# Ten more norms summed on GpSimd in f32, with one matmul with ones each

## The chip, the cores and the metric

The kernel runs on the 8 NeuronCores of one Trainium2 chip, as one program without communication between cores: each core takes one prompt sequence (2048 tokens) and 16 of the 128 sample sequences (64 tokens). The time is the device time of the slowest core, in microseconds (us). The engines of a core are TensorE (PE in the profile; PEld is its weight load), VectorE (DVE), ScalarE (ACT), GpSimd (POOL) and SyncE (SP), which only issues transfers here.

## The reference

Two layers, each a token mixer, a feed-forward with a short causal convolution, and a gated per-layer embedding (PLE); the first mixer is recurrent (RG-LRU), the second a chunked gating (gMLP). Seven kinds of RMS norm stand between them. What matters here is the norm, and where it stands:

```python
def rmsnorm(x, g):
    xf = x.astype(jnp.float32)
    y = xf * lax.rsqrt(jnp.mean(xf * xf, axis=-1, keepdims=True) + EPS)
    return (y * g.astype(jnp.float32)).astype(x.dtype)

for i in range(DEPTH):
    xn = rmsnorm(h, norm_mix[i])        # recurrent layer (i = 0): "nm0"
    ...
    y, tail = conv_ffn(rmsnorm(h, norm_ffn[i]), ...)     # first feed-forward: "nf0"
    ...
    gate = jax.nn.sigmoid(rmsnorm(h, norm_ple[i]) @ ple_w_gate[i])
    h = h + gate * (p[i] @ ple_w_proj[i])
out = rmsnorm(h, norm_final)            # "nfin"
```

## The kernel before

The residual stream `H` stays in SBUF for the whole program, in f32 and transposed: 8 chunks of 128 channels on the partitions, 2112 tokens along the free axis. The tokens are cut into six tiles of 352 (`TILES`; the sixth holds 288 prompt and 64 sample tokens). The final norms and the last embedding use seven tiles (`FTILES`): five of 352, then 224 and 128. All matmuls are in bf16.

A norm of a tile (`norm`) needs the sum of squares over 1024 channels, that is over 8 chunks and 128 partitions. It has two forms. In the plain form, each of the 8 chunks is squared into bf16 and TensorE sums all eight with a matrix of ones (value 1/1024): 8 matmuls into one PSUM bank. The squares go to ACT, or alternately to ACT and POOL (`["act", "pool"] * 4`). In the other form, chosen where `sqs` is a pair (offset, number of f32 slots), ACT squares all 8 chunks in f32 into 4 slots, POOL adds them up one after the other in f32, the last addition writes bf16, and one matmul with ones sums over the partitions. Behind either form ACT takes logarithm and exponential (the reciprocal root), and DVE scales the 8 chunks. The core of the second form is:

```python
at = [0] + [1 + (c - 1) % (nf - 1) for c in range(1, KC)]
for c in range(KC):
    act(fv[at[c]], hv(c, c0, n), AF.Square)
    if 0 < c < KC - 1:
        tt(fv[0], fv[0], fv[at[c]], ALU.add, eng="pool")
tt(total, fv[0], fv[at[KC - 1]], ALU.add, eng="pool")
mm(ps, onesD.all(), total, True, True)
```

Slot 0 holds the running total, slots 1 to 3 take the other squares in turn, so the square of chunk 4 goes where that of chunk 1 was. The slots lie in the tile's own output buffer, which is 4 x 352 x 4 bytes. The second form is already used by the norms of the gMLP (`nm1`), of the second feed-forward (`nf1`) and by most of the embeddings (`np0`, `np1`).

Recurrent layer (`for ti in range(6)`): for each tile come the projection (`xb_group`), a convolution as four matmuls with diagonal matrices (`conv_group`), the output of the tile two before (`out_group`), the two recurrence gates (`ri_group`, tanh on ACT) and the gate of the tile before (`gate_group`, gelu on ACT). Exponentials (`exp_step`), square roots (`sqrt_step`) and the scan (`chain_step`) follow on ACT, POOL and DVE. The norm of the next tile (`lru_norm`) runs in the background. ACT's functions lie in different tables, so they are held in phases by order hints: the norm's logarithm waits for the exponentials (`phase("exp")`), and the square roots wait for both. The seven PSUM banks `B7` go round among all these groups. POOL also does two 3-column copies a chunk, which hand the convolution its past.

First feed-forward: the norms of tiles 2 to 5 (`xn2` to `xn5`), the scan of the last recurrent tile (`lru_tail`, with two small copies a chunk of its last state into `OH`) and its output (`lru_out`) run in the background of the first weight slice. At tile 3 of that slice, SP stores `OH` and then loads `st_fc`, the convolution's past of the sample tokens, which tile 5 needs.

Final norms: after the embedding of a tile, `final(ti)` goes into a second background queue, with the stores behind it.

The order of the instructions is not that of the code: `Prog.order` lists all operations with a cost, a due time and their predecessors, and places them engine by engine by a planner's own clock. Every changed operation can therefore move its neighbours. On the chip each engine works through its list in order and waits by semaphores.

The helpers record all operations, so the profile's lines are those of the helpers: L531 is `act` (ACT), L542 `tt`, L558 `ts`, L567 `stt`, L572 and L574 `cp` (ACT and others), L583 `mm`, L597 and L601 the issue of loads and stores, L1013 the scan.

## Time and profile before

| what | us |
|---|---|
| runs of the kernel before | 1719.86, 1987.65, 2009.15 |
| median of these | 1987.65 |
| the profiled execution: its time | 1719.86 |
| its span, core 7, first to last instruction | 1716.6 |
| spans of the eight cores | 1709.9 to 1716.6 |
| PE busy | 1645.4 |
| DVE busy | 1258.0 |
| ACT busy | 945.9 |
| POOL busy | 578.6 |

The span is that of the profiled execution on the slowest core; the rest of its time lies around the span. Busy times count an instruction's whole duration. A long matmul run is told best by its number of matmuls in a stretch, since matmuls overlap. "Granted clock" is the share of TensorE's full 2.4 GHz that the chip granted. A wait is put down to the engine or transfer whose signal came last.

### The profile page before, as it was taken

The page shows a single profiled execution, that of the slowest core. Times are in us where ns is not written, and L with a number is a line of the kernel's source. Part 1 is how long each engine was busy: PE and PEld are TensorE (multiplying, and loading weights), DVE is VectorE, ACT ScalarE, POOL GpSimd, SP SyncE. Part 2 cuts the span into 40 slices and gives each one's busy share as a digit, 9 for nine tenths or more (in the row PEclk, how much of TensorE's full clock was granted, in tenths as well). Part 3 has the DMA queues.
Part 4 walks back from the last instruction along what each step waited for, and adds up shares of the span by engine and source line. Part 5 has one row for each costly group of instructions (what it writes and reads, how often), then busy time and mean ns, then how long its engine had stood idle before and what let it go on. Part 6 is the DMA issues. An engine that isn't in the chain of part 4 may idle for free.

```text
span 1716.6 us, 35680 instructions; the slowest of 8 cores (1709.9 to 1716.6 us)
## 1 busy us (share of the span) xinstructions
PE 1645.4 (96%) x10895; PEld 1051.8 (61%) x10895; DVE 1258.0 (73%) x2646; ACT 945.9 (55%) x1901; POOL 578.6 (34%) x1054
## 2 busy tenths in 40 slices
PE   5899999989999999999999999899999999999996
PEld 3566666556666666666555556566666666666654
DVE  4776696977777676777757777887776767777786
ACT  4877779644434444456655443874444444555756
POOL 1144454322111111136774443822111111254543
PEclk9999999999999999999999999999999999999998
DMA  8710040074221212120076000134340404001112
GB/s 163 174 51 2 2 80 1 4 143 73 36 40 28 47 30 46 19 45 1 11 135 112 1 1 4 33 56 87 59 75 1 74 1 75 2 5 39 39 49 102
DMA packets 24218, 83.49 MB, mean 49 GB/s; under 512 B 1888, under 2 KB 15520, under 8 KB 18272
## 3 DMA queue, kind: packets, MB, share of 16 engines
q0 software_dynamic: 9712, 59.16, 20.1%
q1 hardware_dynamic: 13344, 20.84, 3.6%
q8 instruction: 92, 1.51, 0.4%
q10 hardware_dynamic: 976, 1.21, 0.2%
q14 instruction: 94, 0.77, 0.2%
HBM read 130.33 MB, written 10.03 MB: 82 GB/s over the span
## 4 chain that ended last, share of the span: by engine, by line
PE 82%; DVE 5%; ACT 4%; issue 4%; DMA 3%; POOL 2%; DVEq 0%; ACTq 0%; POOLq 0%; SPq 0%
PE PS L583 82%; DVE SB L567 3%; ACT SB L531 2%; POOL SB L542 1%; ACT L531 1%; DVE SB L542 1%; DMA SB<-xT 1%; DMA SB<-st_fc 1%; DMA SB<-lru_w_x 1%; ACT SB L572 0%; ACT PS L531 0%; DMA SB<-lru_w_x_in 0%; DVE SB L574 0%; POOL SB L574 0%; DVEq L293 0%
## 5 line engine op out<-in xcount | busy, mean ns | idle before, releaser
L583 PE MATMUL PS<-SB 128*128 128x352 bf16 (+7 forms) x10895 | 1645.4, 313 | 63.3 <-ACT SB L531 26.9
L583 PEld LDWEIGHTS PS<-SB 128*128 128x128 bf16 x10895 | 1051.8, 98 | 656.7 <-issue 103.3
L567 DVE SCALAR_TENSOR_TENSOR SB<-SB 128x352 f32<-128x352 f32 (+2 forms) x700 | 389.9, 576 | 223.2 <-ACT SB L572 194.6
L542 DVE TENSOR_TENSOR SB<-SB,PS 128x352 f32<-128x352 f32 (+3 forms) x968 | 462.6, 512 | 57.0 <-PE PS L583 39.3
L542 POOL TENSOR_TENSOR SB<-SB 128x352 f32<-128x352 f32 (+9 forms) x422 | 380.2, 914 | 314.6 <-DVE SB L567 120.6
L531 ACT ACTIVATE SB<-SB 128x352 f32<-128x352 f32 (+5 forms) x670 | 321.4, 505 | 232.3 <-DVE SB L567 139.8
L531 ACT ACTIVATE SB<-PS,SB 128x352 f32<-128x352 f32 (+1 forms) x432 | 256.9, 614 | 342.4 <-PE PS L583 326.9
L574 POOL COPY SB<-SB 128x2 f32<-128x2 f32 (+2 forms) x456 | 142.1, 317 | 633.7 <-ACT SB L572 469.6
L567 DVE SCALAR_TENSOR_TENSOR SB<-SB,PS 128x352 bf16<-128x352 f32 (+6 forms) x448 | 223.3, 548 | 92.1 <-ACT PS L531 50.3
L531 ACT ACTIVATE SB<-PS 128x352 f32<-128x352 f32 (+8 forms) x234 | 107.7, 472 | 116.0 <-PE PS L583 87.3
L572 ACT ACTIVATE SB<-PS 128x352 f32<-128x352 f32 (+2 forms) x376 | 152.8, 420 | 23.5 <-PE PS L583 8.6
L531 ACT ACT_TABLE_LOAD x103 | 132.1, 1283 | 46.3 <-PE PS L583 35.2
L542 DVE TENSOR_TENSOR SB<-SB 128x352 f32<-128x352 f32 (+9 forms) x187 | 98.7, 553 | 13.4 <-ACT SB L531 7.7
L1013 DVE TENSOR_TENSOR_SCAN SB<-SB 128x352 f32<-128x352 f32 x48 | 46.9, 978 | 4.0 <-DVE SB L542 0.5
L567 DVE SCALAR_TENSOR_TENSOR SB<-PS,SB 128x384 f32<-128x384 f32 (+2 forms) x56 | 28.8, 528 | 21.6 <-PE PS L583 19.8
L1383 DVE BATCH_NORM_STATS2 SB<-SB 128x6 f32<-128x512 f32 (+1 forms) x34 | 23.3, 686 | 8.8 <-ACT SB L531 8.4
L558 DVE TENSOR_SCALAR SB<-SB 128x1024 bf16<-128x1024 f32 (+3 forms) x30 | 20.2, 683 | 11.9 <-POOL SB L542 11.3
L597 POOL DMA_DIRECT2D SB<-ffn_w_up x24 | 13.2, 550 | 34.8 <-PE PS L583 31.9
L531 ACT ACTIVATE PS<-PS,SB 128x352 f32<-128x352 f32 (+5 forms) x43 | 22.4, 521 | 1.7 <-DVE SB L556 0.7
L531 ACT ACTIVATE PS<-PS 128x352 f32<-128x352 f32 (+5 forms) x43 | 19.1, 444 | 2.5
L597 POOL DMA_DIRECT2D SB<-ffn_w_down x12 | 6.5, 541 | 36.8 <-PE PS L583 29.9
L577 POOL MEMSET SB<- 128x2 f32 x48 | 4.5, 98 | 41.1 <-DVE SB L567 39.4
(28 smaller groups left out, 73.0 us busy)
## 6 DMA issues: line engine op xcount, KB each, us to landing
SB<-ffn_w_up POOLq DMA_DIRECT2D x24, 1024.0 KB, 11.5
SB<-ffn_w_down POOLq DMA_DIRECT2D x12, 1024.0 KB, 9.7
SB<-xT SPq DMA_DIRECT2D x10, 704.0 KB, 9.4
yT<-SB SPq DMA_DIRECT2D x10, 704.0 KB, 3.3
SB<-ple_w_gate POOLq DMA_DIRECT2D x2, 2048.0 KB, 18.5
...
SB<-lru_w_x_in POOLq DMA_DIRECT2D x4, 512.0 KB, 10.2
...
```

The lines of the kernel that those rows point to most:

```text
L531: return emit("act", lambda e: e.activation(out=out.ap, in_=in_.ap, func=func, **kw), R=rr, W=[out], cost=c, table=TABLES.get(func), order ...
L542: emit(eng, lambda e: e.tensor_tensor(out=out.ap, in0=a.ap, in1=b.ap, op=op), R=[a, b], W=[out], cost=c)
L558: emit(eng, lambda e: e.tensor_scalar(out=out.ap, in0=a.ap, scalar1=s1a, scalar2=s2a, op0=op0, op1=op1), R=rr, W=[out], cost=c)
L567: emit("dve", lambda e: e.scalar_tensor_tensor(out=out.ap, in0=a.ap, scalar=sa, in1=b.ap, op0=op0, op1=op1), R=rr, W=[out], cost=c)
L572: emit("act", lambda e: e.activation(out=out.ap, in_=in_.ap, func=AF.Copy), R=[in_], W=[out], cost=0.1 + 0.00095 * n)
L574: emit(eng, lambda e: e.tensor_copy(out=out.ap, in_=in_.ap), R=[in_], W=[out], cost=ew_cost(eng, out, in_))
L577: emit(eng, lambda e: e.memset(out.ap, val), W=[out], cost=0.1)
L583: emit("pe", lambda e: e.matmul(ps.ap, lhsT=lhsT.ap, rhs=rhs.ap, start=start, stop=stop), R=[lhsT, rhs], W=[ps], cost=max(0.05, 0.000427 * ...
L597: emit(eng, lambda e: e.dma_start(out=out.ap, in_=in_), R=[] if after is None else [after], W=[out], dma=True, key=key, cost=0.9 if eng == ...
L1013: emit("dve", lambda e: e.tensor_tensor_scan(out=m.ap, data0=a.ap, data1=b.ap, initial=ini.ap, op0=ALU.mult, op1=ALU.add), R=[a, b, ini], ...
L1383: emit("dve", lambda e, so=so, si=si: e.bn_stats(out=so.ap, in_=si.ap), R=[si], W=[so], cost=0.69)
```

## The change

Ten norms get the second form, where they had the first with squares on ACT and POOL alternately: the recurrent norms of tiles 3, 4 and 5 (`lru_norm`, `ti > 2`), those of the first feed-forward of tiles 3, 4 and 5 (`xn3` to `xn5`), and the final norms of tiles 0 to 3 (`j < -1`, with `j = ti - 5`). For each of them ACT now does 8 squares into f32 (4 into bf16 before), POOL 7 additions (4 squares before), and TensorE one matmul (8 before). Nothing else is edited.

```diff
@@ lru_norm
-            return norm(c0, n, "nm0", [xn.v(c, (0, n)) for c in range(KC)], None, sqeng,
+            return norm(c0, n, "nm0", [xn.v(c, (0, n)) for c in range(KC)], (xn.off, 4) if ti > 2 else None, sqeng,
                         order=(lambda: phase("exp")) if phased else None, done=lambda op: keep("rstd", op))
@@ background of the first feed-forward
         bg.append(("xn2", xn_norm("nf0", 2, None, ["act", "pool"] * 4, False)))
-        bg.append(("xn3", xn_norm("nf0", 3, None, ["act", "pool"] * 4, False)))
+        bg.append(("xn3", xn_norm("nf0", 3)))
         bg.append(("tail", lru_tail()))
-        bg.append(("xn4", xn_norm("nf0", 4, None, ["act", "pool"] * 4, False)))
+        bg.append(("xn4", xn_norm("nf0", 4)))
         bg.append(("out", lru_out()))
-        bg.append(("xn5", xn_norm("nf0", 5, None, ["act", "pool"] * 4, False)))
+        bg.append(("xn5", xn_norm("nf0", 5)))
@@ final
-            return norm(c0, n, "nfin", outs, [x.v(c, (x0, x0 + n)) for c in range(KC)],
+            return norm(c0, n, "nfin", outs, (x.off, 4) if j < -1 else [x.v(c, (x0, x0 + n)) for c in range(KC)],
                         "act" if last else ["act", "pool"] * 4, after=put, banks=BF5 if j < 0 else BF)
```

On TensorE the three stretches of 352-column matmuls become shorter; these rows are the whole difference there that is not a split of a row (the first stretch reaches through the recurrent layer, the second through the first feed-forward, the third through the second one):

```order
-L583 MATMUL PS<-SB 128x352 x1152
+L583 MATMUL PS<-SB 128x352 x1139
-L583 MATMUL PS<-SB 128x352 x8
-L583 MATMUL PS<-SB 128x352 x1640
+L583 MATMUL PS<-SB 128x352 x1619
-L583 MATMUL PS<-SB 128x352 x3905
+L583 MATMUL PS<-SB 128x352 x3877
```

That is 21, 21 and 28 matmuls fewer. On POOL, in the recurrent layer where tile 3 is projected and the norm of tile 4 is made, the passes are squares or additions (L542) and the 3-column copies of the convolution's past (L574), in the difference of before (-) and now (+):

```order
-L542 TENSOR_TENSOR SB<-SB 128x352 x2
-L574 COPY SB<-SB 128x3 x2
-L542 TENSOR_TENSOR SB<-SB 128x352 x2
-L574 COPY SB<-SB 128x3 x2
-L542 TENSOR_TENSOR SB<-SB 128x352
-L574 COPY SB<-SB 128x3 x2
+L542 TENSOR_TENSOR SB<-SB 128x352 x5
+L574 COPY SB<-SB 128x3
+L542 TENSOR_TENSOR SB<-SB 128x352
+L574 COPY SB<-SB 128x3
+L542 TENSOR_TENSOR SB<-SB 128x352
+L574 COPY SB<-SB 128x3 x2
```

Five additions now stand ahead of the first of these copies, and the seventh behind the second. On ACT, at the same place, `SB<-PS` of L531 is a gate's gelu, L572 the eviction of a projection, `SB<-PS,SB` that of a convolution, and `SB<-SB` a square or an exponential. Before:

```order
L531 ACTIVATE SB<-PS 128x352 x5
L531 ACTIVATE SB<-SB 128x352 x3
L572 ACTIVATE SB<-PS 128x352
L531 ACTIVATE SB<-SB 128x352
L531 ACTIVATE SB<-PS 128x352
L572 ACTIVATE SB<-PS 128x352
L531 ACTIVATE SB<-PS,SB 128x352
```

and now:

```order
L531 ACTIVATE SB<-PS 128x352 x6
L531 ACTIVATE SB<-SB 128x352 x4
L572 ACTIVATE SB<-PS 128x352
L531 ACTIVATE SB<-SB 128x352
L531 ACTIVATE SB<-PS 128x352
L531 ACTIVATE SB<-SB 128x352 x4
L531 ACTIVATE SB<-PS,SB 128x352
```

The eviction of the second projection (the second L572 of before) no longer stands among the squares: the sixth square, an exponential and the last two squares come first. On DVE, in the first feed-forward, L567 with `SB<-SB,PS` is the scaling of the norm of tile 4, L542 an accumulation out of PSUM, and the COPY rows are the first two of the sixteen copies into `OH`. Before:

```order
L567 SCALAR_TENSOR_TENSOR SB<-SB,PS 128x352 x8
L542 TENSOR_TENSOR SB<-SB,PS 128x352
L574 COPY SB<-SB 128x1
L542 TENSOR_TENSOR SB<-SB,PS 128x352
L574 COPY SB<-SB 128x16
```

and now:

```order
L567 SCALAR_TENSOR_TENSOR SB<-SB,PS 128x352 x4
L542 TENSOR_TENSOR SB<-SB,PS 128x352
L567 SCALAR_TENSOR_TENSOR SB<-SB,PS 128x352 x4
L542 TENSOR_TENSOR SB<-SB,PS 128x352 x3
L574 COPY SB<-SB 128x1
L574 COPY SB<-SB 128x16
```

Four accumulations stand between the start of that scaling and the second copy, where two stood before.

## Rows read from the trace of the kernel before

**Rows 1.** Spans and granted clock by core: the slowest.
```profile
core 7: 1716.6 us, clock 0.992
```

**Rows 2.** The page's first part: busy us, share of the span, instructions, by engine.
```profile
PE 1645.4 (96%) x10895; PEld 1051.8 (61%) x10895; DVE 1258.0 (73%) x2646; ACT 945.9 (55%) x1901; POOL 578.6 (34%) x1054
```

**Rows 3.** Busy time by stage: stretch, length, engines (instructions), granted clock, DMA share, GB/s.
```profile
40.00:280.00 240.00, 229.85 (x1529) 147.09 (x1530) 173.75 (x382) 193.58 (x384) 99.02 (x200) 0.99 0.26 57
280.00:370.00 90.00, 79.44 (x508) 49.25 (x506) 73.41 (x157) 59.65 (x103) 28.44 (x55) 0.97 0.27 53
370.00:740.00 370.00, 370.00 (x2486) 242.74 (x2485) 265.59 (x580) 150.48 (x325) 60.10 (x174) 1.00 0.25 45
...
1500.00:1650.00 150.00, 148.05 (x985) 95.28 (x983) 119.47 (x237) 93.20 (x187) 76.52 (x112) 1.00 0.11 34
1650.00:1717.00 67.00, 49.34 (x381) 34.15 (x381) 47.29 (x112) 40.15 (x82) 23.05 (x34) 0.92 0.21 75
```

**Rows 4.** Groups by form, 40 to 280 us: count | busy us, mean ns | idle, releasers.
```profile
L542 POOL TENSOR_TENSOR SB<-SB 128x352 f32<-128x352 f32 x40 | 32.1, 815 | 6.4 <-ACT SB L531 5.5 <-DVE SB L567 0.8
...
L542 POOL TENSOR_TENSOR SB<-SB 128x352 bf16<-128x352 f32 x32 | 27.0, 864 | 97.9 <-PE PS L583 92.8 <-DVE SB L542 2.7 <-DVE SB L574 2.2
```

**Rows 5.** Timeline, squares of tile 4's norm: start us, us, instruction, [idle before <-releaser].
```profile
123.66 1.26 ACT L531 ACTIVATE SB<-SB 128x352 bf16<-128x352 f32 x3
123.72 1.78 POOL L542 TENSOR_TENSOR SB<-SB 128x352 bf16<-128x352 f32 x2 [21.15 <-PE PS L583]
...
127.11 1.83 POOL L542 TENSOR_TENSOR SB<-SB 128x352 bf16<-128x352 f32 x2
```

**Rows 6.** Timeline of ACT, 137 to 149 us.
```profile
138.05 0.53 ACT L531 ACTIVATE PS<-PS,SB 128x352 f32<-128x352 f32 x1
...
139.47 0.46 ACT L531 ACTIVATE PS<-PS 128x352 f32<-128x352 f32 x1
...
142.55 2.80 ACT L531 ACTIVATE SB<-SB 128x352 f32<-128x352 f32 x7
145.37 1.28 ACT L531 ACT_TABLE_LOAD   x1
146.66 2.78 ACT L531 ACTIVATE SB<-PS,SB 128x352 f32<-128x352 f32 x6
```

**Rows 7.** Timeline of PE, 137 to 149 us.
```profile
146.32 0.46 PE L583 MATMUL PS<-SB 128*128 128x352 bf16 x2 [1.32 <-DVE SB L542]
147.36 1.95 PE L583 MATMUL PS<-SB 128*128 128x352 bf16 x11 [0.58 <-ACT SB L531]
```

**Rows 8.** Busy time in two recurrent tiles, from the squares to the tanh.
```profile
124.00:147.00 23.00, 21.46 (x143) 13.65 (x141) 9.79 (x19) 21.46 (x43) 16.54 (x36) 1.00 0.01 1
...
82.00:105.00 23.00, 22.18 (x148) 13.95 (x145) 13.84 (x26) 21.73 (x45) 17.53 (x38) 1.00 0.41 141
```

**Rows 9.** Chain that ended last, 338 to 372 us: start us, us, what.
```profile
346.51 0.34 SPq L601
...
347.02 18.45 DMA SB<-st_fc
```

**Rows 10.** Timeline of PE, 340 to 372 us.
```profile
366.27 6.00 PE L583 MATMUL PS<-SB 128*128 128x352 bf16 x21 [4.09 <-ACT SB L572]
```

**Rows 11.** Busy time by stage, 360 to 380 us (columns as in rows 3).
```profile
360.00:380.00 20.00, 15.91 (x89) 9.38 (x88) 12.42 (x32) 5.62 (x16) 4.99 (x21) 0.83 0.48 112
```

**Rows 12.** Timeline of DVE, 338 to 347 us: an accumulation out of PSUM.
```profile
338.46 0.52 DVE L542 TENSOR_TENSOR SB<-SB,PS 128x352 f32<-128x352 f32 x1
```

**Rows 13.** Timelines, 86.4 to 89.2 us, and DVE alone, 117.3 to 120 us.
```profile
86.49 2.54 DVE L567 SCALAR_TENSOR_TENSOR SB<-SB 128x352 f32<-128x352 f32 x3
86.58 2.07 POOL L542 TENSOR_TENSOR SB<-SB 128x352 bf16<-128x352 f32 x2
...
117.46 2.26 DVE L567 SCALAR_TENSOR_TENSOR SB<-SB 128x352 f32<-128x352 f32 x5
```

## The prediction

> **What bounds the kernel now.** I read the spans of the cores first, since the slowest core is the time. Core 7 ends last at 1716.6 us [rows 1], and its own execution took 1719.86 us, so 3.3 us lie around the span. All sums below are made against 1719.86. The median of the three runs shown is 1987.65 us; no row of this profile shows what the other two runs did in their extra 270 us, so the forecast is for an execution like the profiled one.
>
> Next the busy shares: TensorE (PE) 96%, VectorE (DVE) 73%, ScalarE (ACT) 55%, GpSimd (POOL) 34% [rows 2]. That is an average over stages, so I cut the span by stage. In the long middle stretches TensorE is never idle: 370.00 of 370.00 us with 2486 matmuls, which prices a 352-column matmul at 370.00/2486 = 0.149 us [rows 3]. The ten norms do not lie there. They lie in three other stretches: 40 to 280 us (recurrent layer, TensorE idle 10.2 us), 280 to 370 us (first slice of the first feed-forward, idle 10.6 us) and 1500 us to the end (idle 2.0 us up to 1650, then 17.7 us in the drain) [rows 3]. So for each norm the question is whether TensorE sets the pace where it stands.
>
> **The change, part by part.** Each of the ten norms loses 7 of its 8 sum matmuls: 70 x 0.149 = 10.4 us of TensorE work. Each gains 4 squares on ACT (8 instead of 4), and POOL does 7 additions in f32 instead of 4 squares, so 3 more. ACT squares run at 1.26 us for three, and eight-long runs at 2.80 us for seven, so 0.40 us each in a row [rows 5, 6]; four are 1.6 us. POOL's two-input passes cost 0.815 us (f32 out) and 0.864 us (bf16 out) in this stretch [rows 4]; three more are 2.6 us. The scaling by the reciprocal root and the stores behind it are the same, and no DMA is moved past another.
>
> *Where the sums become ready.* The additions form one chain, since each reads the running total. Today POOL starts at 123.72 and ends its last square of that tile at 127.11 + 1.83 = 128.9 us [rows 5]. Seven chained additions of 0.87 from about 124.2 end near 130.5, plus hops. Then ACT wants the sum for the logarithm only at 138.05 us [rows 6], because the exponentials of the tile before must go first. So 7 us of exponentials cover the longer chain; without that cover it would cost the 1.6 us by which it ends later. ACT squares five to eight now wait for POOL to free their slot, and behind them on ACT stand the evictions of the same tile, for which TensorE waits (seven banks). The last square needs the fourth addition, at about 124.2 + 4 x 0.87 = 127.7 us, against squares that end at about 126.6 today. The new ACT order puts an exponential and an eviction between the later squares, so I price this wait together with ACT's own load, next.
>
> *Recurrent layer, three norms.* From the squares to the first tanh, ACT is the busiest engine: 21.46 of 23 us in 124 to 147, 21.73 in 82 to 105 [rows 8]. The chain is exponentials, logarithm (138.05), root (139.47), seven square roots (142.55), a table load (145.37), then tanh at 146.66 us [rows 6], and that tanh is what frees the banks: TensorE stands still for 1.32 us before 146.32 and 0.58 us before 147.36 [rows 7]. So TensorE's 1.04 us (7 x 0.149) saved earlier in the tile are only waited out here, and what decides is ACT: 1.6 us more work against 23.00 - 21.46 = 1.5 us of idle. If all idle takes it, nothing changes (0); if none does, +1.6 us a tile; if ACT did not bind, -1.04. I take +0.8 a tile, the middle of the two ACT cases since part of today's idle is waiting for TensorE's results and cannot be filled. Three tiles: +2.4 us (bounds -3.1 and +4.8).
>
> *First feed-forward, three norms.* At 366.27 us TensorE has its longest stall there, 4.09 us [rows 10], and the chain through it is told by three pieces: 16 small copies of the recurrent state on DVE end just before SyncE issues at 346.51, the load of st_fc then takes 18.45 us from 347.02, and TensorE resumes [rows 9, 10]. SyncE's queue holds the store of the state ahead of that load, so the load hangs on those copies. Behind the stall TensorE runs its next 21 matmuls in 6.00 us, 0.286 each, twice 0.149 [rows 10]: the granted clock of 360 to 380 is 0.83 on average [rows 11], part of it at 1.2 instead of 2.4 GHz. The norm of tile 5 stands at about 350 us, after the load is issued: its 1.04 us only lengthen the stall, 0. The norms of tiles 3 and 4 stand ahead of the copies: -2.1 us. But the new DVE order puts two more accumulations of 0.52 us [rows 12] ahead of the second copy: +1.0 us. I take -1.0 us (bounds -2.1 if the accumulations fit into DVE's waits, and +1.0 if ACT and DVE, not TensorE, set the copies).
>
> *Final norms, four.* From 1500 to 1650 TensorE is busy 148.05 of 150 us, ACT 93.20 and POOL 76.52 [rows 3], so three norms could give 3.1 us. Two of POOL's extra additions in a row can hold a residual addition of the gated embedding, which runs on POOL too. I take -2.0 us (bounds -3.1 and 0). The fourth stands in the drain after 1650, where TensorE is busy only 49.34 of 67 us [rows 3]: 0 (bounds -1.04 and +1.6, ACT's four squares).
>
> *DVE beside POOL.* Three DVE passes with both tensors in SBUF take 2.54 us while POOL runs two passes of 2.07 us; five of the same shape take 2.26 us with POOL silent [rows 13]: 0.85 against 0.45 us. So a microsecond of POOL addition can cost DVE up to 0.47 us of such work. The Trainium skill (GPSIMD Engine Reference, Key points) says that POOL shares its SBUF interfaces with VectorE and contends with DVE instructions with two SBUF inputs; the trace agrees, 0.85 against 0.45. It speaks against this change: 30 more POOL passes of 0.864 are 26 us, at most 12 us of DVE time. In the recurrent tiles the additions fall where DVE is busy 9.79 of 23 us [rows 8], so it is covered; in the middle of 280 to 370 it is not (73.41 of 90 us [rows 3]): two norms there, 6 x 0.864 x 0.47 = 2.4 us, which I put into the upper end only.
>
> Sum: +2.4 - 1.0 - 2.0 + 0 = -0.6 us, so 1719.86 - 0.6 = **1719.3 us**.
>
> **The rivals.**
> *Every saved matmul counts.* TensorE is 96% busy [rows 2], and 10.4 us come off: 1709.5 us. Against it: the stalls of [rows 7, 10] are ended by ACT and a DMA, and take back at least the six norms in front of them. The Trainium skill (Perfetto Trace Analysis, Identifying the Most-Contended Engine) says to take the engine with the highest occupancy first, and warns that matmul busy share is no measure of TensorE's headroom; by its first half alone the time would be this rival's. Chance 0.1.
> *ACT and POOL hold the recurrent tiles.* One mechanism: a square waits in ACT's queue for its slot, and the eviction behind it frees its bank late. Price: up to the 1.6 us of squares plus the 1.1 us by which the last square is late (127.7 against 126.6), 2.7 a tile, 8.1 us for three, with -1.0 and -2.0 elsewhere: +5.1, 1725.0 us. With the 2.4 us of DVE contention 1727.4. It decides once the chain of additions runs at over 1.0 us a piece, since POOL's passes are seen at 2.07/2 = 1.04 us beside DVE [rows 13]. This one ends slower than before. Chance 0.25.
> *The change does not do what it says.* The orders show 21, 21 and 28 matmuls fewer, so this is excluded.
> The forecast, gains and losses that cancel within some microseconds: chance 0.65.
>
> **How the numbers follow.** A gain of 10.4 is 0.6% and the worst sum here 7.5 us, 0.4%. About 2% (34 us) is what a measurement of this kernel can tell from no change; no rival comes near it. Faster by over 2%: 0.01; within 2%: 0.96; slower by over 2%: 0.03, for a stall that grows long enough to pull the granted clock down in several tiles, as at 366 us. The range for 8 in 10 leaves out the full gain and the far end of the loss: 1711 to 1729 us. The likeliest case alone spans 1715 to 1724.
>
> **What would show it.** Right: TensorE busy time falls by about 10 us, its idle time rises by nearly as much; the stalls before the tanh (today 1.9 us at 146) are longer by 1 to 2 us in three tiles; the stall at the st_fc load is 4 to 6 us; ACT busy is up by about 16 us, POOL by about 26. Wrong: the first feed-forward slice begins earlier than today (then ACT did not bind), or by more than 5 us later (then the slots hold ACT); or DVE's two-input passes are longer and TensorE waits for DVE between 280 and 370; or the load of st_fc lands at another time than about 18 us after its issue.

## The result, and the profile after

The changed kernel takes 1728.51 us (median of its runs, 1725.98 to 1934.29), the kernel before 1720.78 us (median of as many runs on the same chip, 1718.20 to 2009.15). Both lists hold a few disturbed executions, and the comparison leaves these out: the ratio is **1.0049, with a 95% interval of 1.0036 to 1.0062**. That is 7.7 us more by the medians, 8.4 us by the ratio, so it is slower, by less than 2%. The forecast was 1719.3 us, a gain of 0.6; the time lies inside the range of 1711 to 1729 only because the range reached out to a rival.

The slowest core, the busy times and the stages, as in [rows 1 to 3] (stages: length, then PE, PEld, DVE, ACT, POOL busy with their instructions, granted clock, DMA share, GB/s):

```profile
core 2: 1728.5 us, clock 0.989
```

```profile
PE 1644.2 (95%) x10819; PEld 1045.9 (61%) x10825; DVE 1268.0 (73%) x2646; ACT 967.3 (56%) x1945; POOL 620.5 (36%) x1084
```

```profile
40.00:280.00 240.00, 220.32 (x1426) 136.43 (x1427) 177.05 (x378) 190.84 (x382) 107.05 (x196) 0.97 0.26 57
280.00:370.00 90.00, 81.10 (x523) 50.66 (x521) 72.94 (x144) 65.58 (x118) 44.46 (x69) 0.98 0.17 26
...
1500.00:1650.00 150.00, 146.89 (x976) 94.14 (x975) 120.16 (x233) 105.83 (x206) 84.84 (x118) 1.00 0.10 29
```

Against [rows 3] the first stage stands out. Between 40 and 280 us TensorE is idle for 19.7 us (10.2 before), does 103 matmuls fewer, of which only 21 were taken away there, and its granted clock is 0.97 on average (0.99 before). ACT, which the prediction made the limit there, is less busy than before, since the tiles are longer. The seventy matmuls are gone (10825 weight loads, 10895 before), but TensorE's busy time has fallen by only 1.2 us of the 10.4. What runs at the half clock counts double: at a mean granted clock of 0.989, core 2 lost 19.0 us of full-speed time (0.011 x 1728.5); before, at 0.992, core 7 lost 13.7 (0.008 x 1716.6) [rows 1]. That is 5.3 of the missing 9.2 us; the rest I cannot place.

Where does the loss arise? The norm of a tile is made while the tile ahead of it is projected, so the changed norms of tiles 3, 4 and 5 show in the first tanh of tiles 2, 3 and 4. I took the same points of the program (the first tanh of a tile, the first gelu of a slice, the end) on all eight cores and compared the medians: first tanh of tile 2 +2.7 us, of tile 3 +6.5, of tile 4 +8.7, end of the recurrent layer +8.8; start of the second slice of the first feed-forward +8.2; start of the last embeddings +7.7; end +7.8. So the three recurrent norms cost nearly 9 us, some 2.9 us a tile; the first feed-forward gives back 0.6, the final norms nothing (the 0.5 us between the second slice and the last embeddings, where nothing was changed, are the scatter of this reading).

One such tile in the changed kernel. POOL's additions for the norm of tile 4 (start, us, instruction, and in brackets the idle time ahead and what ended it), where [rows 5] has four squares:

```profile
130.89 0.94 POOL L542 TENSOR_TENSOR SB<-SB 128x352 f32<-128x352 f32 x1 [21.24 <-ACT SB L531]
132.03 0.97 POOL L542 TENSOR_TENSOR SB<-SB 128x352 f32<-128x352 f32 x1 [0.20 <-POOL SB L542]
...
136.69 0.93 POOL L542 TENSOR_TENSOR SB<-SB 128x352 f32<-128x352 f32 x1
137.56 0.19 POOL L574 COPY SB<-SB 128x3 bf16<-128x3 bf16 x1
138.13 0.93 POOL L542 TENSOR_TENSOR SB<-SB 128x352 bf16<-128x352 f32 x1 [0.38 <-POOL SB L574]
```

Each addition starts 1.14 to 1.18 us after the one ahead: 0.93 to 0.97 us of work and 0.20 us in which POOL waits for its own last result, which the next one reads. From the first start to the last end this takes 8.2 us (139.06 - 130.89); the squares of before took 5.2 (128.94 - 123.72). The 3-column copy at 137.56 hands the second projection its past, and stands behind six additions. ACT in the same stretch, to be laid beside [rows 6]:

```profile
129.86 1.65 ACT L531 ACTIVATE SB<-SB 128x352 f32<-128x352 f32 x4
...
137.84 0.47 ACT L572 ACTIVATE SB<-PS 128x352 bf16<-128x352 f32 x1 [0.48 <-POOL SB L574]
...
145.76 0.52 ACT L531 ACTIVATE PS<-PS,SB 128x352 f32<-128x352 f32 x1
...
153.29 0.94 ACT L531 ACTIVATE SB<-SB 128x352 f32<-128x352 f32 x2 [0.56 <-POOL SB L558]
154.24 1.28 ACT L531 ACT_TABLE_LOAD   x1
155.54 3.23 ACT L531 ACTIVATE SB<-PS,SB 128x352 f32<-128x352 f32 x7
```

The eviction of the second projection waits for that copy (137.84), and at the far end of the tile two square roots wait for POOL's last clip of the exponentials (153.29). From the first square to the first tanh it is now 25.7 us (155.54 - 129.86), 23.0 before (146.66 - 123.66). And TensorE, to be laid beside [rows 7]:

```profile
140.27 4.43 PE L583 MATMUL PS<-SB 128*128 128x352 bf16 x28 [0.76 <-ACT SB L572]
145.49 5.83 PE L583 MATMUL PS<-SB 128*128 128x352 bf16 x38 [0.79 <-ACT SB L572]
151.58 1.35 PE L583 MATMUL PS<-SB 128*128 128x352 bf16 x8 [0.26 <-ACT SB L531]
153.48 0.46 PE L583 MATMUL PS<-SB 128*128 128x352 bf16 x2 [0.55 <-DVE SB L542]
155.69 28.86 PE L583 MATMUL PS<-SB 128*128 128x352 bf16 x181 [1.75 <-DVE SB L542]
```

The tile now has 4.1 us of stalls where it had 1.90. Behind the longest one the granted clock falls. The same stretch of 105 us before and after (windows), and the 8 us around that stall:

```profile
100.00:205.00 105.00, 100.41 (x665) 64.22 (x664) 74.64 (x158) 78.98 (x162) 36.73 (x80) 1.00 0.01 1
```

```profile
100.00:205.00 105.00, 93.87 (x586) 56.60 (x585) 69.80 (x135) 81.32 (x164) 52.14 (x97) 0.97 0.00 1
...
152.00:156.00 4.00, 1.70 (x11) 0.66 (x8) 3.90 (x8) 3.39 (x7) 2.92 (x5) 0.91 0.00 0
156.00:160.00 4.00, 4.00 (x20) 2.15 (x19) 3.23 (x7) 3.28 (x9) 0.00 (x0) 0.67 0.00 2
```

Before, TensorE ran these 105 us at full clock on this core (on one of the other seven the clock fell once). Now (0.09 + 0.33) x 4 = 1.7 us of full-speed time are lost to 1.2 GHz around 156 us, and as much after the stall at 110. For the three tiles of this core: idle up by 8.1 us (5.6 to 13.7 between 78 and 290 us), 3.4 us lost to the clock, 21 x 0.149 = 3.1 us of matmuls saved; 8.1 + 3.4 - 3.1 = 8.4. The median of the cores lost 8.8. Four of the eight cores have one such fall of the clock where this one has two (1.7 us less), so the sum tells of what kinds the loss is, and its size only roughly.

### The profile page after: what moved, and what is told of

Read it like the earlier page. It is cut to its first block, busy times and chain, and to the rows that moved or that the text cites. A ratio compares the mean times of both kernels' runs of the same rounds, so it can differ in the third digit from the quotient of the medians.

```text
span 1728.5 us, 35643 instructions; the slowest of 8 cores (1716.5 to 1728.5 us)
## 1 busy us (share of the span) xinstructions
PE 1644.2 (95%) x10819; PEld 1045.9 (61%) x10825; DVE 1268.0 (73%) x2646; ACT 967.3 (56%) x1945; POOL 620.5 (36%) x1084
## 4 chain that ended last, share of the span: by engine, by line
PE 78%; ACT 5%; DVE 5%; issue 5%; POOL 4%; DMA 3%; DVEq 0%; ACTq 0%; POOLq 0%; SPq 0%
PE PS L583 78%; POOL SB L542 3%; DVE SB L567 3%; ACT SB L531 3%; DVE SB L542 2%; ACT L531 1%; DMA SB<-xT 1%; DMA SB<-st_fc 1%; ACT SB L572 1%; DMA SB<-lru_w_x 1%; ACT PS L531 0%; DMA SB<-lru_w_x_in 0%; POOL SB L574 0%; DVE SB L574 0%; DVE SB L1013 0%
## 5 line engine op out<-in xcount | busy, mean ns | idle before, releaser
L583 PE MATMUL PS<-SB 128*128 128x352 bf16 (+5 forms) x10819 | 1644.2, 313 | 76.8 <-ACT SB L531 29.4
L583 PEld LDWEIGHTS PS<-SB 128*128 128x128 bf16 x10825 | 1045.9, 98 | 675.0 <-issue 126.1
L567 DVE SCALAR_TENSOR_TENSOR SB<-SB 128x352 f32<-128x352 f32 (+2 forms) x700 | 394.2, 582 | 224.6 <-ACT SB L572 194.6
L542 DVE TENSOR_TENSOR SB<-SB,PS 128x352 f32<-128x352 f32 (+3 forms) x968 | 462.3, 512 | 91.1 <-PE PS L583 78.2
L542 POOL TENSOR_TENSOR SB<-SB 128x352 f32<-128x352 f32 (+9 forms) x452 | 415.9, 933 | 307.2 <-ACT SB L531 138.2
L531 ACT ACTIVATE SB<-SB 128x352 f32<-128x352 f32 (+5 forms) x710 | 340.1, 505 | 239.9 <-DVE SB L567 141.6
L531 ACT ACTIVATE SB<-PS,SB 128x352 f32<-128x352 f32 (+1 forms) x432 | 256.5, 616 | 332.3 <-PE PS L583 326.3
L574 POOL COPY SB<-SB 128x2 f32<-128x2 f32 (+2 forms) x456 | 142.4, 317 | 611.7 <-ACT SB L572 443.9
L567 DVE SCALAR_TENSOR_TENSOR SB<-SB,PS 128x352 bf16<-128x352 f32 (+6 forms) x448 | 223.4, 548 | 60.3 <-ACT SB L531 34.4
L531 ACT ACTIVATE SB<-PS 128x352 f32<-128x352 f32 (+8 forms) x234 | 107.7, 471 | 109.6 <-PE PS L583 83.7
L572 ACT ACTIVATE SB<-PS 128x352 f32<-128x352 f32 (+2 forms) x376 | 153.0, 421 | 23.8 <-POOL SB L574 8.8
L542 DVE TENSOR_TENSOR SB<-SB 128x352 f32<-128x352 f32 (+9 forms) x187 | 103.8, 579 | 9.7 <-ACT SB L531 5.8
L567 DVE SCALAR_TENSOR_TENSOR SB<-PS,SB 128x384 f32<-128x384 f32 (+2 forms) x56 | 28.8, 529 | 21.5 <-PE PS L583 19.8
L558 DVE TENSOR_SCALAR SB<-SB 128x1024 bf16<-128x1024 f32 (+3 forms) x30 | 18.6, 632 | 11.7 <-POOL SB L542 11.1
L597 POOL DMA_DIRECT2D SB<-ffn_w_up x24 | 13.1, 548 | 34.4 <-PE PS L583 31.5
L558 POOL TENSOR_SCALAR SB<-SB 128x352 f32<-128x352 f32 x36 | 23.9, 688 | 0.5 <-POOL SB L542 0.5
L531 ACT ACTIVATE PS<-PS,SB 128x352 f32<-128x352 f32 (+5 forms) x43 | 22.4, 521 | 1.5 <-DVE SB L556 0.7
L531 ACT ACTIVATE PS<-PS 128x352 f32<-128x352 f32 (+5 forms) x43 | 19.1, 445 | 2.3
L574 DVE COPY SB<-SB 128x1 f32<-128x1 f32 (+1 forms) x72 | 15.3, 212 | 6.9 <-ACT SB L572 4.4
## 6 DMA issues: line engine op xcount, KB each, us to landing
SB<-ple_w_gate POOLq DMA_DIRECT2D x2, 2048.0 KB, 18.5
```

What stands on the lines that cost most here:

```text
L531: return emit("act", lambda e: e.activation(out=out.ap, in_=in_.ap, func=func, **kw), R=rr, W=[out], cost=c, table=TABLES.get(func), order ...
L542: emit(eng, lambda e: e.tensor_tensor(out=out.ap, in0=a.ap, in1=b.ap, op=op), R=[a, b], W=[out], cost=c)
L558: emit(eng, lambda e: e.tensor_scalar(out=out.ap, in0=a.ap, scalar1=s1a, scalar2=s2a, op0=op0, op1=op1), R=rr, W=[out], cost=c)
L567: emit("dve", lambda e: e.scalar_tensor_tensor(out=out.ap, in0=a.ap, scalar=sa, in1=b.ap, op0=op0, op1=op1), R=rr, W=[out], cost=c)
L572: emit("act", lambda e: e.activation(out=out.ap, in_=in_.ap, func=AF.Copy), R=[in_], W=[out], cost=0.1 + 0.00095 * n)
L574: emit(eng, lambda e: e.tensor_copy(out=out.ap, in_=in_.ap), R=[in_], W=[out], cost=ew_cost(eng, out, in_))
```

## The experiments

Eighteen kernels, in five groups; the code cuts are shortened. All times are medians beside the kernel before in the same session (1719.5 to 1720.8 us), with the ratio and its interval. A ratio here is good to about 0.2%, 3 to 4 us, so I read small differences from the traces. For that I use one table throughout, worked out from ACT's timeline in the tile where tile 3 is projected and the norm of tile 4 is made (median of four cores). All points are counted in us from the start of the seventh gelu of the gates (123.30 in the kernel before): end of ACT's last square, start of the eviction of the second projection, end of the last exponential, start of the first tanh, and the same seventh gelu one tile later, which is the length of the tile.

| kernel | last square | 2nd eviction | last exp. | first tanh | tile | time against before |
|---|---|---|---|---|---|---|
| before | 3.3 | 4.0 | 14.1 | 23.4 | 41.8 | |
| changed | 6.8 | 8.3 | 15.4 | 26.0 | 45.2 | +7.7 |
| s1_act_twice | 3.9 | 4.1 | 14.5 | 23.8 | 42.2 | +0.1 |
| s2_pool_twice | 3.3 | 5.2 | 15.4 | 24.7 | 44.8 | +8.1 |
| t1_short_adds | 6.8 | 7.7 | 14.3 | 24.9 | 44.4 | +9.2 |
| r1_act8 | 5.4 | 3.8 | 15.7 | 24.5 | 44.5 | +10.0 |
| f1_fill | 5.4 | 3.8 | 15.7 | 24.5 | 42.9 | +7.7 |
| r2_dve_add | 4.6 | 4.5 | 15.6 | 24.3 | 44.1 | +7.5 |
| r3_head_dve | 8.3 | 5.1 | 18.1 | 26.5 | 47.0 | +14.9 |
| r5_slots | 3.9 | 8.5 | 15.1 | 25.7 | 44.4 | +12.2 |
| r6_mix_dve | 5.7 | 5.6 | 15.1 | 24.4 | 42.8 | +7.5 |
| r7_mix_pool | 6.0 | 9.7 | 13.1 | 27.8 | 45.9 | +11.2 |
| r8_act0 | none | 5.6 | 10.6 | 22.8 | 41.0 | -0.4 |
| p1_cost | 7.3 | 9.5 | 12.4 | 27.5 | 46.8 | +18.5 |
| b2_3 | 4.7 | 4.6 | 15.3 | 24.6 | 44.6 | +6.7 |

One regularity holds in the fourteen rows below the first: **the tile is longer by as much as its first tanh is later, plus 0 to 1.7 us** (plus 2.1 in r3; 0.3 and 0.2 us less in r7 and r8). It is TensorE's work plus the wait for that tanh, and where the wait is long, the clock often falls too. The table is of one tile of the three. In the tile ahead of it (first tanh of tile 2, median of eight cores) some kernels differ: there the first tanh of s2_pool_twice is 4.2 us later than before, that of r6_mix_dve 3.1 and that of r8_act0 1.9, and t1_short_adds is no earlier than the changed kernel (26.8 us both).

### The three parts of the change, one by one

Each kernel has the change at one or two of its three places and is the kernel before elsewhere.

```diff
 # e1_lru, in lru_norm
-  [xn.v(c, (0, n)) for c in range(KC)], None, sqeng,
+  [xn.v(c, (0, n)) for c in range(KC)], (xn.off, 4) if ti > 2 else None, sqeng,
 # e2_nf0 (and the same for xn4 and xn5)
-  bg.append(("xn3", xn_norm("nf0", 3, None, ["act", "pool"] * 4, False)))
+  bg.append(("xn3", xn_norm("nf0", 3)))
 # e3_fin, in final
-  "nfin", outs, [x.v(c, (x0, x0 + n)) for c in range(KC)],
+  "nfin", outs, (x.off, 4) if j < -1 else [x.v(c, (x0, x0 + n)) for c in range(KC)],
 # e4_nf0_fin: both edits of e2_nf0 and e3_fin
```

> Only the change's first part: the norms of recurrent tiles 3, 4 and 5 square in f32 and are added on POOL (the feed-forward and final norms as before). Theory 'recurrent tiles hold it' (ACT and POOL together stretch each of the three tiles, the rival of the prediction): about 2.7 to 2.9 us a tile, so 8 to 9 us slower than before (near 1728.5 to 1730 against 1720), and the first tanh of tiles 3, 4 and 5 about 3, 6 and 9 us later. Theory of the prediction (only ACT's longer squares count, 0.8 us a tile): 2.4 us slower, near 1722.

> Only the change's second part: the first feed-forward norms of tiles 3, 4 and 5. Prediction's term: -1.0 us (bounds -2.1 to +1.0). Rival 'every saved matmul counts': 21 matmuls, -2.1 to -3 us. If instead the additions on POOL delay a load or an eviction there, +1 us or more, and the wait of PE before the first feed-forward's second slice grows from 4.1 us.

> Only the change's third part: four final norms. Prediction's term: -2.0 us (bounds -3.1 to 0 for three of them, and -1.04 to +1.6 for the one in the drain). The stage marks of the changed kernel (7.7 us late where the final stage starts, 7.8 at the end) say 0 instead: what three norms gain would be given back in the drain. So -2 by the prediction, within 0.5 of 0 by the second theory.

> The change without its recurrent part (second and third part together). If the parts add up and the recurrent part alone costs the time: -0.5 to -1.0 us against before, so 7.5 to 9 us less than the whole change. By the prediction's terms -3.0 us. If the parts interact (the later start of the feed-forward made its part of the loss), the whole change is not the sum of this run and the run with the recurrent part alone.

Measured: the recurrent part alone 1730.57 us, +10.3 (1.0053, 1.0031 to 1.0076). The first feed-forward alone 1717.23, -3.1 (0.9974, 0.9948 to 1.0000). The final norms alone 1720.37, +0.1 (0.9994, 0.9971 to 1.0017). The last two together 1717.73, -2.6 (0.9973, 0.9949 to 0.9997). The parts add up within their intervals: 10.3 - 2.6 = +7.7, what the whole change costs. The recurrent part is the whole loss. The feed-forward gains 3.1 us by these times, what its 21 matmuls are worth, but the interval reaches from 0 to 9 us. By the stage marks, from the end of the recurrent layer to the second slice, it gains 1.0 us alone and 0.6 in the whole change, and two runs that leave this stage as it was (e1_lru, e3_fin) come out 1.1 us longer there, so its size is not told more closely than 1 to 3 us. The final norms gain nothing that these runs can tell; the rows below suggest that TensorE waits out what it saves. From 1500 us to the end, before and with that part alone (windows):

```profile
1500.00:1717.00 217.00, 197.39 (x1366) 129.43 (x1364) 166.76 (x348) 133.35 (x268) 99.57 (x145) 0.98 0.14 47
```

```profile
1500.00:1719.00 219.00, 196.34 (x1348) 128.75 (x1346) 168.78 (x349) 148.32 (x293) 113.93 (x158) 0.97 0.14 46
```

28 matmuls, 4.2 us of work, came off, but TensorE's busy time is down by only 1.1 us, its idle time up by 3.1 (19.6 to 22.7, in a stretch 2 us longer), and the clock is a little lower. Those cores start that stage at different times, so these rows say no more than that.

### In place: which engine's time counts in a recurrent tile

Whatever moves a norm's work to another engine also makes the planner place other instructions elsewhere. These three leave every instruction where it is and only make some longer or shorter (on ACT, POOL and DVE the order through the recurrent layer is the same, read from the traces). The third leaves the sum of six of the eight squares out of those norms for 344 of 352 columns.

```diff
 # s1_act_twice, on the kernel before, nm0 of tiles 3 to 5 (scr: unused space)
-  act(sq, hv(c, c0, n), AF.Square)
+  [e.activation(out=o.ap, in_=x.ap, func=AF.Square) for o in (scr, sq)]
 # s2_pool_twice, likewise
-  tt(sq, hv(c, c0, n), hv(c, c0, n), ALU.mult, eng="pool")
+  [e.tensor_tensor(out=o.ap, in0=x.ap, in1=x.ap, op=ALU.mult) for o in (scr, sq)]
 # t1_short_adds, on e1_lru, the first six additions
-  tt(fv[0], fv[0], fv[at[c]], ALU.add, eng="pool")
+  e.tensor_tensor(out=f0.ap[:, 0:8], in0=f0.ap[:, 0:8], in1=fc.ap[:, 0:8], op=ALU.add)
```

> The kernel before, in the plain form, with every engine's order as it was; only each of ACT's four squares in the norms of recurrent tiles 3 to 5 is made twice (the second result goes to unused space). So ACT has 1.6 us more a tile, in place, and nothing else moves. Theory 'ACT's time in these tiles is what counts': 5 to 10 us slower than before, as in the run with all eight squares on ACT (+10). Theory 'the new order that the planner makes around other squares and sums counts, not the time': 0 to 2 us slower.

> The kernel before with its order as it was; only each of POOL's four squares in the norms of recurrent tiles 3 to 5 is made twice, 3.5 us more of POOL a tile, where the changed kernel has three more passes and chained ones. Theory 'POOL's time counts, since copies of the convolution's past and the passes on the exponentials queue behind the norm': 5 to 10 us slower than before, evictions on ACT waiting for POOL. Theory 'the new order counts': 0 to 2 us slower.

> The recurrent part alone, every engine in exactly its order, but the first six additions of the norms of tiles 3 to 5 work on 8 of 352 columns (so those norms sum only two of the eight squares: this part of the computation is left out). So the chain on POOL is some 4 us shorter a tile and nothing is moved; ACT's eight squares stay. Theory 'POOL's longer chain, with the copies of the convolution's past behind it, is the cause': the loss of 11 us falls to 0 to 4 us. Theory 'the order that the planner made, or ACT's squares': 8 to 12 us slower than before, as with whole additions.

Measured: ACT's squares twice 1719.59 us, +0.1 (0.9990, 0.9958 to 1.0022). POOL's squares twice 1727.57, +8.1 (1.0037, 1.0010 to 1.0064). Short additions 1729.18, +9.2 (1.0053, 1.0037 to 1.0069), where whole ones cost +10.3. TensorE at the first gates of tile 3 and behind them, before, with ACT's squares doubled, and with POOL's:

```profile
147.36 39.40 PE L583 MATMUL PS<-SB 128*128 128x352 bf16 x262 [0.58 <-ACT SB L531]
```

```profile
146.01 0.46 PE L583 MATMUL PS<-SB 128*128 128x352 bf16 x2 [1.59 <-DVE SB L542]
147.03 39.40 PE L583 MATMUL PS<-SB 128*128 128x352 bf16 x262 [0.57 <-ACT SB L531]
```

```profile
150.84 0.46 PE L583 MATMUL PS<-SB 128*128 128x352 bf16 x2 [1.31 <-DVE SB L542]
151.88 24.55 PE L583 MATMUL PS<-SB 128*128 128x352 bf16 x152 [0.58 <-ACT SB L531]
176.96 1.80 PE L583 MATMUL PS<-SB 128*128 128x352 bf16 x11 [0.52 <-ACT SB L572]
179.32 14.94 PE L583 MATMUL PS<-SB 128*128 128x352 bf16 x99 [0.56 <-POOL SB L574]
```

With 1.6 us more on ACT a tile, TensorE keeps its long run of 262 matmuls, and the stall ahead grows from 1.90 to 2.16 us: most of the added time went into ACT's idle time, and the first tanh is 0.4 us later. It was not quite free: in the profiled execution the clock fell once in these tiles on seven of the eight cores (before, on one), and the first tanh of tile 5 came 1.2 us later than before (median of the cores; with POOL's squares doubled, 7.8). With 3.2 us more on POOL (3.81 + 2.96 against 1.78 + 1.83), new stalls stand within the tile, one behind an eviction and one behind a copy. POOL's queue, with the squares twice (the doubled squares are made at L816):

```profile
126.85 3.81 POOL L816 TENSOR_TENSOR SB<-SB 128x352 bf16<-128x352 f32 x4 [21.31 <-PE PS L583]
130.60 0.92 POOL L574 COPY SB<-SB 128x3 bf16<-128x3 bf16 x2
131.48 2.96 POOL L816 TENSOR_TENSOR SB<-SB 128x352 bf16<-128x352 f32 x4
```

The first copies come after 3.81 us of squares (2.68 us after the first square started before [rows 5], 3.75 now), and the second eviction 1.2 us later than before. So 3.2 us a tile on POOL count and 1.6 on ACT hardly do: the prediction priced the wrong engine. But the third run forbids the short story "so it is POOL's chain". With the order of e1_lru, which in these tiles is that of the changed kernel, and additions of 0.20 us (L782):

```profile
133.65 0.20 POOL L782 TENSOR_TENSOR SB<-SB 128x8 f32<-128x8 f32 x1 [0.54 <-ACT SB L531]
133.79 0.19 POOL L574 COPY SB<-SB 128x3 bf16<-128x3 bf16 x1
136.04 0.20 POOL L782 TENSOR_TENSOR SB<-SB 128x8 f32<-128x8 f32 x1 [2.06 <-ACT SB L531]
136.18 0.19 POOL L574 COPY SB<-SB 128x3 bf16<-128x3 bf16 x1
```

POOL now waits 2.06 us for ACT's seventh square, which stands behind the first exponential on ACT; the copy for the second projection stands behind the addition of that square, so the second eviction is still 3.7 us later than before (7.7 against 4.0). Of the 2.6 us by which the first tanh is late, the shorter chain gives back 1.1 (26.0 to 24.9); 1.5 us remain with an unburdened POOL. ACT's four more squares made 0.4 us of such a delay with nothing moved (s1_act_twice), so by what is left over most of it comes from the order in which the work is placed; no run shows that part alone. The late tanh is enough to bring the clock down in two or three tiles of each core, so the time hardly falls.

### On other engines

```diff
 # r1_act8, on the kernel before (plain form, bf16 squares, eight matmuls)
-  [xn.v(c, (0, n)) for c in range(KC)], None, sqeng,
+  [xn.v(c, (0, n)) for c in range(KC)], None, "act" if ti > 2 else sqeng,
 # r8_act0, likewise
+  [xn.v(c, (0, n)) for c in range(KC)], None, ["dve", "pool"] * 4 if ti > 2 else sqeng,
 # r2_dve_add, on e1_lru, all seven additions of nm0
-  tt(fv[0], fv[0], fv[at[c]], ALU.add, eng="pool")
+  tt(fv[0], fv[0], fv[at[c]], ALU.add, eng="dve")
 # r3_head_dve, on e1_lru (and the copy into xh likewise)
-  cp(xb.v((0, 3)), xh.v(c, (0, 3)), eng="pool" if ti else "dve")
+  cp(xb.v((0, 3)), xh.v(c, (0, 3)), eng="dve")
 # r5_slots, on e1_lru: the total in f32, the other squares in six bf16 slots
-  at = [0] + [1 + (c - 1) % (nf - 1) for c in range(1, KC)]
+  at = [0] + [1 + (c - 1) % 6 for c in range(1, KC)]
 # r6_mix_dve (additions on DVE) and r7_mix_pool (on POOL), on e1_lru, odd c
-  act(fv[at[c]], hv(c, c0, n), AF.Square)
+  tt(fv[at[c]], hv(c, c0, n), hv(c, c0, n), ALU.mult, eng="dve")
```

> The recurrent norms of tiles 3 to 5 keep the plain form (bf16 squares, eight matmuls), but ACT makes all eight squares: ACT has the four more squares of the changed kernel, POOL has nothing to do for these norms. Theory 'ACT's longer squares cost it': most of the 11 us of the recurrent part alone appears, 6 to 11 us slower than before, the first tanh of tiles 3 to 5 about 2 to 3 us later each. Theory 'POOL's chain of additions costs it' (1.17 us from one to the next, with copies of the convolution's past and later passes queued behind it): 0 to 3 us slower than before, and POOL is free early.

> The recurrent part alone, with its seven additions on DVE instead of POOL; ACT's work and the four slots stay. Theory 'POOL's chain': the loss of 11 us falls to 0 to 4 us, since an addition on DVE takes about half of 0.9 us and no copy stands behind it on POOL. Theory 'ACT's squares': still 6 to 11 us slower than before. Theory 'waits for a slot': in between, since the slots come free sooner.

> The recurrent part alone, additions on POOL, but the 3-column copies of the convolution's past run on DVE, so that no eviction of a projection waits for POOL's queue. Theory 'the copies behind the additions hold the evictions, and these TensorE': the 11 us fall to 2 to 5 us. Theory 'POOL itself is late with its later passes (products and clips of the exponentials), or ACT': still 8 to 11 us slower than before.

> The recurrent part alone, with the running total in f32 and six bf16 slots for the other squares instead of three f32 ones: squares two to seven wait for no slot. Theory 'a square waits in ACT's queue for its slot and holds the evictions behind it' (the rival of the prediction): the 11 us fall by 1.1 us a tile or more, to 8 us or less, and the tanh come earlier. Theory 'the chain on POOL': 10 to 11 us slower as before, since the chain is as long.

> The recurrent part alone, with both loads taken off: of the eight f32 squares ACT makes four (as in the kernel before) and DVE four, and DVE makes the seven additions. So ACT has its old load, POOL has none of this, TensorE has 21 matmuls fewer. Theory 'either ACT's four more squares or POOL's chain is enough to hold a tile by 3 us': the loss of 11 us is gone, -3 to +1 us against before, and no fall of the granted clock between 100 and 205 us. Theory 'the longer way from squares to sum, on whatever engine': still 4 us or more slower than before.

> As the run before, but the seven additions are on POOL: ACT has its old load, POOL's chain is that of the changed kernel. Theory 'ACT's squares alone': -3 to +2 us against before. Theory 'POOL's chain alone is enough too': 5 to 9 us slower than before, with stalls of TensorE behind evictions that wait for POOL's copies, as in the changed kernel (0.76 us at 138.24 us).

> The plain form in the recurrent tiles 3 to 5 (bf16 squares, eight matmuls), with four squares on DVE and four on POOL: ACT has four squares fewer than before, POOL the same. Theory 'ACT holds the recurrent tiles already in the kernel before': 1 to 4 us faster than before, TensorE's stall before the first gates (1.32 and 0.58 us at 146 us) shorter. Theory 'it is not ACT there but DVE or POOL': within 1 us of before or slower.

Measured: all squares on ACT 1729.48 us, +10.0 (1.0057, 1.0035 to 1.0079). Additions on DVE 1727.00, +7.5 (1.0044, 1.0028 to 1.0060). Copies on DVE 1734.38, +14.9 (1.0084, 1.0068 to 1.0100). More slots 1731.63, +12.2 (1.0070, 1.0054 to 1.0086). Squares on ACT and DVE with additions on DVE 1727.51, +7.5 (1.0048, 1.0035 to 1.0062); with additions on POOL 1731.23, +11.2 (1.0068, 1.0055 to 1.0082). No square on ACT 1719.57, -0.4 (1.0000, 0.9990 to 1.0010).

Read together, they speak against three single causes. Each of these kernels has an order of its own, so what they can show is that the loss stays when a cause is taken away.
- *A square's wait for its slot*, the rival's mechanism: with six slots the squares end at 3.9 us instead of 6.8, and the tanh still comes at 25.7. It is not the slots. In the changed kernel itself ACT stands idle ahead of a square for POOL's additions once in the three tiles of the profiled core, for 0.26 us.
- *The copies on POOL that hold the evictions*, alone: with the copies on DVE the second eviction is back at 5.1 us, but the exponentials end at 18.1 and the tanh comes at 26.5. The delay moved to the other branch.
- *ACT's load*, alone: the mixed form has ACT's old four squares and nothing of the norm on POOL, and still lost 7.5 us. And the run with all squares on ACT lost 10 us, while the same ACT time in place cost 0.1; its gelu of the eighth gate stands behind all eight squares, its exponentials begin 8.3 us after the seventh gelu (6.2 before).

The first tanh hangs on two branches, evictions with convolutions and exponentials with root and square roots, both woven on ACT in a fixed order and fed by POOL. Every new form of this norm changed the weave, and every one had its first tanh about 1 us late or more in at least one of the three tiles. With no square on ACT it is 0.6 us earlier in the tile of the table, but 1.9 us later in the one ahead, around 100 us, and the whole takes as long as before (-0.4).

### The planner's order

```diff
 # p1_cost, on e1_lru, all seven additions of nm0 (the planner's cost was 0.94)
-  tt(fv[0], fv[0], fv[at[c]], ALU.add, eng="pool")
+  tt(fv[0], fv[0], fv[at[c]], ALU.add, eng="pool", c=1.17)
 # b1: the changed kernel with nm0 as in r6_mix_dve
 # b2_3: the changed kernel with nm0's additions on DVE, and for c >= 3
-  act(fv[at[c]], hv(c, c0, n), AF.Square)
+  act(fv[at[c]], hv(c, c0, n), AF.Square, order=phase("gelu"))
```

> The recurrent part alone, but the planner is told 1.17 us for an addition of these norms (the spacing seen in the changed kernel) where it took 0.94, so it places the copies and the passes behind the additions by the true length. Theory 'the planner's order is wrong because it knows the chain too short': the 11 us fall to 5 us or less. Theory 'the work itself does not fit, whatever the order': 9 to 13 us slower than before.

> The whole change, but with the recurrent norms as in the run with four squares on ACT, four on DVE and the additions on DVE; the first feed-forward and final norms as in the changed kernel. If the recurrent loss is gone and the parts add up: 3 to 6 us faster than before (the feed-forward and final parts together gave 2.6 us), about 1714 to 1717. If DVE becomes the bound in the recurrent tiles: 0 to 5 us slower than before.

> The whole change, but the recurrent norms add on DVE, and ACT's squares four to eight are ordered behind the last gelu of the tile, so that the exponentials are not held by a gelu that stands behind all eight squares (as in the runs with eight squares on ACT and none of it on POOL: there the first exponential came 8.0 to 8.3 us after the seventh gelu). Theory 'the late gelu makes their loss': the recurrent tiles lose 0 to 3 us, and with the feed-forward and final parts (-2.7 us) the time is 1717 to 1720. Theory 'it is another part of the order': the recurrent tiles lose 6 to 8 us as with DVE's additions before, so 1723 to 1725.

Measured: true cost told 1737.95 us, +18.5 (1.0094, 1.0068 to 1.0120). The whole change with the mixed form 1729.26, +9.3 (1.0053, 1.0041 to 1.0066). The whole change with DVE's additions and the gelu first 1726.69, +6.7 (1.0039, 1.0026 to 1.0052).

Both of my ideas of the order fell. A planner that knows the chain's length places it even worse (second eviction 9.5 us, tanh 27.5): it is not one wrong number. And with the last gelu ahead (1.5 us after the seventh, 4.8 in r2) the first tanh came at 24.6, no earlier than r2's 24.3. So the late gelu is not what holds those versions either. For the whole change with the mixed form, 7.5 and -2.6 should have given +4.9; the parts miss by 4.4 us, about as much as the three intervals together allow, and I cannot tell chance from cause there. What a good order would be stays open.

### The clock behind the stall

```diff
 # f1_fill, on r1_act8, in ri_group for 2 < ti < 6: NF = 2 for c = 1, 3 for c = 2 (psr only)
   psr = B7(n)
+  for kl in range(2 * NF[c]):
+      fill(psr, lw_a.v(2 * h + kl % 2, ...), xc[2 * h + kl % 2].v((0, n)), kl % 2 == 0, kl % 2 == 1)
```

> The run with all eight squares on ACT (plain form), with the same order, and 14 matmuls a tile made additionally (2.1 us of work whose result is overwritten) just ahead of TensorE's stall before the first gates of tiles 3 to 5. There the stalls of 2.1 to 3.2 us were followed by 3.41 us at half clock in each tile, which cost 1.7 us. Theory 'half of the loss is the clock that falls after the stall': with TensorE busy in the stall the clock stays at 1.00, and the time falls by 3 to 5 us, to about 1725. Theory 'the clock costs nothing, since the engines wait anyway': 1729 to 1733, as without the additional matmuls or slower.

Measured: 1727.12 us, +7.7 (1.0048, 1.0011 to 1.0085), where the run without filling has +10.0; by these times alone that is inconclusive. The traces decide. TensorE without and with the filling, at the gates of tiles 3 and 4:

```profile
153.81 41.38 PE L583 MATMUL PS<-SB 128*128 128x352 bf16 x264 [3.15 <-ACT SB L531]
198.24 7.05 PE L583 MATMUL PS<-SB 128*128 128x352 bf16 x34 [3.05 <-ACT SB L531]
```

```profile
150.49 37.31 PE L586 MATMUL PS<-SB 128*128 128x352 bf16 x248 [1.10 <-ACT SB L532]
...
193.25 11.94 PE L586 MATMUL PS<-SB 128*128 128x352 bf16 x78 [0.98 <-ACT SB L532]
```

(The edit moves L583 to L586 and L531 to L532.) And the clock in the windows around these stalls, without and with:

```profile
148.00:156.00 8.00, 4.84 (x27) 2.66 (x26) 7.33 (x16) 7.85 (x16) 2.17 (x6) 0.90 0.00 0
192.00:200.00 8.00, 4.95 (x29) 2.72 (x27) 7.27 (x16) 7.96 (x16) 2.84 (x9) 0.93 0.01 2
```

```profile
148.00:156.00 8.00, 6.90 (x47) 4.17 (x44) 7.51 (x18) 6.43 (x13) 0.00 (x0) 1.00 0.01 3
192.00:200.00 8.00, 7.02 (x47) 4.30 (x46) 7.59 (x17) 5.37 (x12) 0.00 (x0) 1.00 0.00 0
```

With 14 useless matmuls in the wait, the stall is 1.1 instead of 3.15 us, the clock stays at 1.00, and from stall to stall it takes 42.8 us instead of 44.4 (193.25 - 150.49, 198.24 - 153.81). ACT's points are the same in both (first tanh 24.5). So 1.7 us a tile are the price of the clock alone; more work made the tile shorter. It is so on all eight cores: without filling the clock falls behind both stalls, with it behind neither. The filling stands in tiles 3 to 5 and so reaches two of the three tiles that lose; in tile 2, without it, the clock falls in both kernels and the tile is as long in both (45.4 us).

Only the change without its recurrent part came out ahead of both kernels, at 0.9973 of the kernel before, with an interval (0.9949 to 0.9997) that just leaves out no change.

## Why the prediction was wrong, point by point

- *What bounds the kernel.* Right: the norms lie where TensorE waits, and of the 10.4 us of matmuls 1 to 3 us were bought, all in the first feed-forward. The rival "every saved matmul counts" held nowhere else.
- *Where the sums become ready.* Wrong. The seven additions were priced at 0.87 us each "end near 130.5", 6.3 us from start to end. They took 8.2: 1.17 us from one to the next, because the 0.20 us for which POOL waits on its own result is in no busy time, and because a pass took 0.93 to 0.97. The seven microseconds of exponentials that were to cover the chain did cover the logarithm, but what was late was not the sum: it was the copies and clips queued behind the additions on POOL. The section on the change showed them there ("Five additions now stand ahead of the first of these copies"), and the working did not price them.
- *Recurrent layer, +2.4 us with bounds -3.1 and +4.8.* **This is the step that failed**: measured +10.3 alone, +8.8 in the whole change. The term asked only how much of ACT's 1.6 us fits into ACT's 1.5 us of idle [rows 8]. That work in place cost 0.1 us (s1_act_twice), and more time on POOL, whose longer chain the term put at nothing, cost 8.1 (s2_pool_twice). The busiest engine of the window was not the one without room. The upper bound missed the loss because it had no term for the order of the evictions, seen but left unpriced, and none for the clock, which it named only for a loss of over 2%: 3.4 us of the 8.4 on the slowest core.
- *First feed-forward, -1.0.* Sign right, and the size no worse than these runs can tell: -3.1 alone by the times (interval 0 to -9), -1.0 alone and -0.6 in the whole change by the stage marks. But the mechanism told was not what happened, so the number is in part luck. The norm of tile 5 was to only lengthen the stall at the st_fc load. But the load was issued 16.3 us later (363.36, before 347.02 [rows 9]). 13.1 of that is the late program on these two cores (first tanh of tile 5 at 240.21, before 227.08); counted from that tanh, the issue is 3.2 us later on seven of the eight cores. POOL stood in the way there too, as the chain of waits shows:

```profile
360.69 0.94 POOL SB L542
...
362.69 0.62 POOL SB L574 x2
363.36 15.39 DMA SB<-st_fc
```

  TensorE's stall behind it was 2.79 us, not "4 to 6" (4.09 in [rows 10]): the load took 15.39 us instead of 18.45 (median of the cores 13.6, before 17.5), why is not shown, and TensorE came to its stall 13.4 us after the issue, before 15.2.
- *Final norms, -2.0 and 0.* Measured +0.1: the saved matmuls became idle time, as far as the rows of that run tell.
- *DVE beside POOL, in the upper end only.* Fair. The Trainium skill (GPSIMD Engine Reference, Key points) speaks of contention between POOL and VectorE. POOL's own side may be in the trace, where the clips (L558) take 688 ns on average between 40 and 280 us, 527 before, with the same 36 of them; that DVE is what lengthens them is not shown. No run here prices it in the total.
- *The rivals.* "ACT and POOL hold the recurrent tiles" had the size (2.7 us a tile, measured 2.9) and the right tripwire, additions at over 1.0 us (1.17). It got 0.25 instead of the forecast's 0.65, and its mechanism, a square that waits for its slot, is refuted (r5_slots, and 0.26 us of such waits in the changed kernel's three tiles). The size was right by another sum: about 2.7 us of idle a tile more, 1.1 us of clock on average over the slowest core's three tiles, less 1.0 us of matmuls saved.
- *What would show it.* "The first feed-forward slice begins by more than 5 us later" came true, with the wrong cause behind it. So did two more signs of being wrong: the load of st_fc landed 15.39 us after its issue, not about 18, and TensorE's waits for DVE's L542 between 280 and 400 us went from 3.2 to 6.2 us. ACT is up by 21.4 us (16 foreseen): the new order has four more table loads of 1.28 us (107, before 103). POOL is up by 41.9 (26), as its passes got longer. TensorE's busy time fell by 1.2 us, not 10.

What stays open: which of the displaced instructions carries the 1.5 us of the first tanh's delay that POOL's chain does not explain, why the versions with nothing of the norm on POOL are 1 us late too, and why the first of the three tiles answers otherwise than the other two.
